# Weight ring of twelve 512 KB slots instead of six of 1 MB

### What is the reference?

```python
proj = jnp.einsum('btkc,kcd->btkd', o_all, w_branch)
y = jnp.einsum('btkd,btkd->btd', gate, proj) @ w_out
...
for e in range(N_EXPERTS):
    he = jax.nn.silu(h @ w_gate[e]) * (h @ w_up[e])
    out = out + combine[..., e:e + 1] * (he @ w_down[e])
```

### Which lines change?

Two constants at the head of the file are changed; everything else follows from them.

```diff
-BPS = 16
-RING = 6
+BPS = 8
+RING = 12
```

### What did one profiled run look like?

How to read it: one execution, slowest core, us unless ns; L and a number is a source line. 1 busy time by engine, 2 the same in 40 slices (tenths; PEclk the granted TensorE clock), 3 DMA queues, 4 the chain that set the end, 5 groups by cost and what they waited for, 6 DMA issues and landing times.

```text
span 2029.0 us, 40318 instructions
## 1 busy us (share of the span) xinstructions
PE 1975.6 (97%) x17106; PEld 1416.9 (70%) x17106; DVE 461.5 (23%) x1189; ACT 291.9 (14%) x737; POOL 143.4 (7%) x246
## 2 busy tenths in 40 slices
PE   8999999999999999999999999999999999999996
PEld 6877777777777778767777556777767675646564
DVE  2343464310000133437431410010100100101011
ACT  2253221100000023522111100000000000000000
POOL 2210121000000010120000300000000000000000
PEclk9999999999999999999999999999999999999998
DMA  8835654365343365463333599999999999999996
GB/s 307 316 132 200 212 187 146 129 209 189 125 145 124 125 206 188 167 208 128 127 125 125 196 407 419 414 418 412 417 418 412 420 411 421 410 421 409 416 419 247
DMA packets 99833, 553.25 MB, mean 273 GB/s; under 512 B 13712, under 2 KB 30128, under 8 KB 40912
## 3 DMA queue, kind: packets, MB, share of 16 engines
q1 hardware_dynamic: 84144, 491.96, 61.7%
q0 software_dynamic: 12720, 48.97, 6.9%
q10 hardware_dynamic: 2800, 9.83, 1.4%
HBM read 532.08 MB, written 24.89 MB: 275 GB/s over the span
## 4 chain that ended last, share of the span: by engine, by line
PE 86%; issue 8%; DVE 5%; DMA 1%; ACT 0%; POOL 0%; DVEq 0%; POOLq 0%; SPq 0%; ACTq 0%
PE bank L481 38%; PE bank L997 36%; PE bank L629 3%; DVE phase_region L1807 1%; PE bank L573 1%; PE bank L684 1%; PE bank L672 1%; PE bank L659 1%; PE bank L776 1%; PE bank L749 1%; PE bank L817 0%; PE bank L964 0%; DVE phase_region L1805 0%; PE bank L885 0%; PE bank L500 0%
## 5 line engine op out<-in xcount | busy, mean ns | idle before, releaser
L997 PE MATMUL bank<-wring,phase_region 128*32 128x512 f32 (+3 forms) x10112 | 867.7, 506 | 0.0
L997 PEld LDWEIGHTS bank<-wring,phase_region 128*32 128x32 f32 x10112 | 570.0, 110 | 297.5 <-issue 145.8
L481 PE MATMUL bank<-xn,wring 128*128 128x288 f32 x2432 | 613.0, 411 | 2.1 <-DVE xn L1548 2.1
L481 PEld LDWEIGHTS bank<-xn,wring 128*128 128x128 f32 x2432 | 460.2, 191 | 136.5 <-issue 12.4
L481 PE MATMUL bank<-phase_region,wring 128*128 128x288 f32 x608 | 148.2, 407 | 3.1 <-DVE mark L1529 2.4
L2088 DVE TENSOR_TENSOR tmp<-phase_region,bank 128x512 f32<-128x512 f32 (+1 forms) x48 | 28.6, 595 | 503.9 <-PE bank L997 503.9
L481 PEld LDWEIGHTS bank<-phase_region,wring 128*128 128x128 f32 x608 | 115.3, 190 | 36.0 <-DVE mark L1529 3.4
L1229 ACT ACTIVATE phase_region<-bank 128x512 f32<-128x512 f32 (+12 forms) x130 | 55.8, 469 | 425.0 <-PE bank L997 296.5
L1504 ACT ACTIVATE phase_region<-bank 128x512 f32<-128x512 f32 (+1 forms) x48 | 26.1, 544 | 530.5 <-PE bank L997 530.5
L2101 DVE COPY phase_region<-bank 32x256 f32<-32x256 f32 x32 | 13.5, 420 | 263.0 <-PE bank L997 262.7
L629 PE MATMUL bank<-pages,wring 128*64 128x128 f32 (+1 forms) x1024 | 59.9, 278 | 0.0
(11 more groups left out here) (338 smaller groups left out, 1149.5 us busy)
## 6 DMA issues: line engine op xcount, KB each, us to landing
wring<-in_wstream SPq DMA_DIRECT2D x449, 1024.0 KB, 8.3
y_rows<-phase_region ACTq DMA_DIRECT2D x25, 384.0 KB, 7.6
pages<-in_cmp_pages POOLq DMA_DIRECT2D x64, 128.0 KB, 4.1
pages<-in_cmp_pages SPq DMA_DIRECT2D x64, 128.0 KB, 4.0
pages<-in_slc_pages POOLq DMA_DIRECT2D x64, 128.0 KB, 4.2
pages<-in_slc_pages SPq DMA_DIRECT2D x64, 128.0 KB, 4.6
out_win_keep<-in_win_rows POOLq DMA_DIRECT2D x2, 4064.0 KB, 26.8
pages<-in_win_kT POOLq DMA_DIRECT2D x4, 1024.0 KB, 5.3
```

Source lines behind the costliest of these rows:

```text
L481: mm = nc.tensor.matmul(ps[:, 0:width], wb, rhs(k), start=(k == 0), stop=(k == n - 1))
L997: mm = nc.tensor.matmul(ps[QT * q:QT * q + QT, out0:out0 + n], lhsT, wring[:, a:a + n], start=start, stop=stop)
```

### How long did it take before?

| what | value |
|---|---|
| time, median of 3 runs | 2033.32 us (2031.13 to 2033.91) |
| profiled execution, its own time | 2030.7 us |
| span of the profiled execution | 2029.0 us |
| TensorE (PE) busy | 1975.6 us, 97% of the span |
| VectorE, ScalarE, GpSimd busy | 461.5, 291.9, 143.4 us |
| chain that ended last | PE 86%, issue 8%, VectorE 5%, DMA 1% |
| expert matmuls (line 997) | 867.7 us, 36% of the chain in the page |
| weight loads | 449 of 1,024 KB |
| moved over the span | 553.25 MB, 273 GB/s in the mean |

### What was expected?

TensorE was taken to bound both halves, with DMA nearly balanced in the expert loop; cuts at 0 to 3.6 us, finer release returning at most 3.9 us and unchanged data cost summed to about +2 us: 2,035 us, between 2,028 and 2,058.

### Faster or slower?

Slower: a run takes 0.9% more time than it did.

The kernel after took 2049.81 us (2049.1 to 2054.06, 4 runs) against 2032.59 us before (2031.13 to 2033.91, 4 runs): a ratio of 1.009, 95% interval 1.0075 to 1.0105. It is slower by 17 us.

What follows compares the result with a forecast made beforehand.

Steps and rivals of the forecast that it cites:

- likeliest case: Whole kernel: time stays within 0.2%, chance 0.47, against 0.13 for faster and 0.40 for slower.
- The place: Before the experts load size doesn't matter (DMA share 0.43); in the expert loop TensorE and DMA (1.01) are nearly balanced.
- sum of +2 us: Whole kernel: all terms together add about 2 us, giving 2,035 us.
- the completion packet: Expert loop, strongest way to slower: 68 ns per completion makes it DMA-bound, 22 us more, 2,055 us; slower overall 0.40.
- two of 4 KB cost no more: Expert loop's weight loads: 4 KB packets at 136 or 158 ns each, against 316 ns for one of 8 KB.
- the reserve: Expert loop: loads land 8.8 us after issue, five slots last about 13 us, leaving some reserve against added completion packets.
- TensorE's term: Expert loop: 24 more matmuls per pass from cuts, over the same columns, cost 0 to 3.6 us in all.
- The return from finer release: Expert loop: finer release of slots can return at most the 3.9 us that TensorE waited for weights.

### Why was the prediction right in its range, and wrong in its likeliest case?

The main cause: the weight loads' runs (unbroken stretches that a load copies from HBM into one partition, one data packet each) shrank from 8 KB to 4 KB, and each added packet cost its DMA engine about 9 ns. With 4 KB runs alone, loads of 1 MB, slots and TensorE's program left as they were, the kernel took 2049.33 us (1.0082 of the kernel before), against 2049.81 us (1.009) for the whole change. Where the DMA engines were the limit, the expert loop took 862.8 us with 8 KB runs (measured with a sixth of its matmuls left out) and 886.7 us with 4 KB runs, 23.9 us more. The loop before took 867.4 us, so 4.6 us of this were to spare; that leaves 19.3 us, and the changed kernel's loop grew by 19.4 us (to 886.8 us).

**The place was right.** The prediction said that nothing would change before the experts, since the DMA engines were at a share of 0.43 there, and that the question lay in the expert loop, where TensorE and the DMA engines were nearly balanced. Outside the loop the kernel did not get slower, and the time fell between the 2,028 and 2,058 us that were given. The forecast of 2,035 us, no change as the likeliest case, was off by 15 us. That the range held was luck in part: its sum of +2 us came from TensorE and put the DMA engines' loss at nothing, and its upper end came from a rival, the completion packet, that turned out not to be the cause.

**The step that failed: "two of 4 KB cost no more".** The price of a 4 KB packet was taken from result stores, 1.9% of 16 engines over 50 us for 112 packets, 158 ns for each of the 96 that carry data, and set against half of the 316 ns that an 8 KB packet of the weight loads took. A share printed as 1.9% may be anything from 1.85 to 1.95%, so those 158 ns are 154 to 162 ns, and the cost in question is 9 ns on 316 ns. The row could not tell the two cases apart, and it was of another queue and the other direction (SBUF to HBM). The weight queue of the changed kernel shows the difference: 100.3% x 16 x 50 us over 4,885 data packets is 164 ns, and twice that is 12 ns more than 316 ns.

**The second step that failed: the reserve.** A load landed 8.8 us after its issue and the ring gave 13 us of lead; the prediction counted the difference as a reserve against the price of the added completion packets. Lead is spent once. What carries a loop of 868 us is the rate, and there the room was 0.5%: with a sixth of TensorE's matmuls left out, the loop with 8 KB runs got only 4.6 us shorter and TensorE waited for weights throughout. The trace of the changed kernel shows both at once: two passes (213 us) without a weight load on the chain that sets the end, then weight loads on it again and again. The load's latency had also been a warning. It was 8.8 us in the middle, where the quickest 1 MB weight load of the kernel before landed in 4.6 us; this fits loads that already wait for one another, though no run took that wait apart.

**The way to slower that was named was right in kind, wrong in the packet.** It held that the loop becomes DMA-bound, but through the completion packet at 68 ns, which would add 22 us. Filling each 1 MB slot by two loads with 4 KB runs instead of one moved the loop by 1.6 us (886.7 to 888.3 us), about 5 ns for each added completion packet; the median moved by 3.5 us (2049.33 to 2052.81 us), about 10 ns each. Neither is clear of noise, and both are far from 68 ns.

**TensorE's term was sized rightly.** It was put at 0 to 3.6 us for 24 more cuts a pass (the loop's 867.4 us less 3.9 us of waits and 860 us for its columns leave 3.5). It was measured by keeping the changed program of TensorE and putting 1 MB loads with 8 KB runs back: 2030.31 us, ratio 0.9993 (0.9982 to 1.0005), with a loop 1.1 us longer. The return from finer release (at most 3.9 us) was not tested by itself; in the changed kernel there was nothing for it to return, because its waits for weights grew from 3.9 to 88.1 us.

On the fixed cost the Trainium skill, "DMA: Bandwidth & Descriptors", section "Why small descriptors are slow (HBM only)", states about three cycles per packet inside the engine and 32 bytes of metadata per operation. An estimate worked out from the Trainium skill's 32-byte beats at 850 MHz (same page, section "Where 436 GB/s comes from") is four cycles or 4.7 ns per packet; the runs here gave 9 ns, and the measurement decides. They also show the cost at 4 and 2 KB, far above the 256 bytes up to which the Trainium skill, in that first section, finds combining packets worthwhile.

On the completion the Trainium skill, "DMA: Bandwidth & Descriptors", section "Anatomy of one DMA — SWDGE (gpsimd) path", says that the semaphore write itself takes about a cycle. It says so of transfers issued from GpSimd, and these loads are issued from SyncE; the 1.6 us between one and two loads per slot don't contradict it.

### What carries over to other kernels?

Before making transfers smaller in a loop where the compute engine and the DMA engines are both near their limit, find out how much rate is to spare: thin out the compute and see how much shorter the loop gets. Count the packets that the change adds per engine and multiply by a cost per packet measured where the DMA engines are the limit; halve the slots, if that is wanted, by a way that keeps the runs long. A deep ring hides latency, not a shortage of rate: here the waits on weights reached the chain only after two passes, when the lead was used up.

### What did the runs show that was not expected?

- Loads that cover 64 partitions run at about half the rate. With each 1 MB slot filled by two loads of 64 partitions and the same 8 KB runs, the loop moved 230 GB/s (1400 to 1800 us) instead of 415, at a DMA share of 1.02, a packet took 581 ns instead of 318 ns, and the kernel 2732.58 us. The Trainium skill, "SBUF — State Buffer", section "Door 1: The DMA port swizzle (why `[64,N]` ≈ `[32,N]`)", says that partitions 0 to 63 reach only 8 of the 16 ports, for an asymptote of about 218 GB/s. The Trainium skill, same page, section "Can I just issue two DMAs to hit both halves?", says that two transfers to the two halves serialize. The measured rate is about 5% above that asymptote, near enough to fit both, but no run here looked at ports.
- The cost per packet is the same from 8 to 4 KB and from 4 to 2 KB, 8.9 and 9.0 ns. Where it arises, in the DMA engine, in HBM or in SBUF, stays open.
- The DMA share is no measure of room. From 1250 to 1358 us it was 1.01 both in the kernel before, where TensorE set the pace, and with part of the matmuls left out, where the DMA engines did. With 4 KB runs it was 1.03 there, and with 2 KB runs 1.05 at 387 GB/s.
